# Prompt attention of a hybrid decoder step: softmax weights inside the turning product, three branches added in one bank

## The chip, the cores and the metric

The kernel runs on one core of a Trainium2 chip. The metric is the device time of one launch in microseconds (us). The kernel before takes 1922.9 us, the median of three runs (1920.86 to 1923.11).

## The reference, cut to what matters

The whole kernel computes one step of a two-layer decoder (native sparse attention beside a state-space mixer, then gated linear attention) for a prompt of 1024 tokens and 32 sample tokens. The change lies in the prompt's attention: eight query heads in two key groups, 128 queries at a time, three branches whose outputs are gated and added.

```python
def masked_softmax(s, mask):
    s = jnp.where(mask, s.astype(F32), -jnp.inf)
    m = jnp.max(s, axis=-1, keepdims=True)
    p = jnp.exp(s - m)
    d = jnp.sum(p, axis=-1, keepdims=True)
    return p / jnp.where(d > 0, d, 1.0)
...
    p_c = masked_softmax(jnp.einsum('bqghd,bngd->bghqn', qg, kc) * scale, mask_c)
    o_c = jnp.einsum('bghqn,bngd->bqghd', p_c.astype(vc.dtype), vc)
...
    o_s = jnp.einsum('bghqk,bgqkd->bqghd', p_s.astype(vg.dtype), vg)
...
    o_w = jnp.einsum('bghql,blgd->bqghd', p_w.astype(vw.dtype), vw)
    g = gates.reshape(b, qb, 3, NSA_KV_HEADS, NSA_HG, 1)
    o = g[:, :, 0] * o_c + g[:, :, 1] * o_s + g[:, :, 2] * o_w
...
    o_a = o_a * jax.nn.silu(z_a)
```

With 16 blocks of 64 keys and a top 16, the selected branch is plain causal attention here; the window branch reaches back 512 keys; the compressed branch has 32 keys.

## The kernel before, in words

The stage is the function `block_attn_prompt` (from line 895). It works through eight tiles of 128 queries. A tile has nine units (`attention_units`, line 882): one compressed unit `cmp` for all eight heads, then four units of the selected branch (`br` 0) and four of the window branch (`br` 1), each for one pair of heads `hh` (one head in each key group, `half` 0 and 1). A unit of tile i has i + 1 key blocks of 128 in branch 0 and at most five in branch 1. So there are eight units each of one, two, three and four blocks, twenty of five, and four each of six, seven and eight.

A unit goes through these steps. `scores(n)` (line 1006, TensorE) writes masks and score products into banks 0 to 3. `head_max` (line 1154, VectorE) takes the negated row maximum of each of the two heads, `head_exp` (line 1096, ScalarE) the exponential with the row sum in `den`. `turn` (line 1034, TensorE) transposes each 128x128 block of exponentials into banks 4 and 5, four blocks to a group, and the groups are copied to `p_T_att` by VectorE and ScalarE in turn (lines 1170 and 1110). `values` (line 1057) multiplies with the value rows into bank 6 or 7, one bank for each branch of a tile.

Normalising comes at the end of a branch. `close` (line 1172, VectorE) forms gate / sum for the eight heads; `turn_coef` (line 1045) spreads these coefficients over the transposed layout with eight products against the identity; ScalarE copies them (line 1118); `scale` (line 1188, VectorE) multiplies the branch's bank by them into `o_scaled`; GpSimd (line 1138) adds the three branches and multiplies with the gate path `o_T`.

Each engine runs its instructions in written order and waits on semaphores. TensorE's order is the loop at line 1081: scores of unit n + 1, turnings of unit n, value products of unit n - 1. A unit of more than four blocks uses all of banks 0 to 3, so its scores wait until the exponentials of the preceding unit are read. A turned group waits until the group two before it is copied out of its bank (`wait_copied`, line 968). ScalarE's and VectorE's loops (lines 1120 and 1200) take, for unit n + 1 and unit n alternately, a head's exponential or maximum and a copy of a turned group. Eight times in the stage TensorE also does a modulation product (`mod_job`, line 996), unrelated to attention.

```python
for n in range(len(units)):
    if n + 1 < len(units):
        scores(n + 1)
    turn(n, groups[n])
    if n:
        values(n - 1)
```

## Time and profile before

| | before |
|---|---|
| median of three runs | 1922.9 us |
| the profiled execution | 1922.46 us |
| its span, first to last instruction | 1920.7 us |
| TensorE busy | 1694.1 us (88%) |
| VectorE, ScalarE, GpSimd busy | 710.6, 570.3, 340.9 us |
| mean granted TensorE clock | 0.942 of full |

The span is what the profile covers; the execution's own time is a little longer. A busy share is an average over stages with different limits, so the stage's own rows, further down, say more than this table. In the timeline rows a line gives start, duration, engine, the line of the program, the operation, and what is written from what; "x8" means eight records merged, and a record is one pass of TensorE, of which a float32 product has two.

### The profile page before, as it was taken

The numbers are of one execution on the slowest core, as the hardware profiler recorded it, in microseconds if no ns is written. First come the engines' busy times: TensorE is split into PE (matmuls) and PEld (weight loads), VectorE is DVE, ScalarE is ACT, GpSimd is POOL, SyncE is SP. The second block draws the span as 40 slices with busy tenths as digits, with TensorE's granted clock in tenths as the row PEclk, the third lists the DMA queues.
The fourth block names the chain that finished last, engine by engine and source line by source line (L and its number), as shares of the span: only waits on it lengthen the run. The fifth ranks groups of instructions, "written<-read, shape, count | busy, mean of one in ns | idle before, by whom it ended". The sixth has DMA issues, their size and how long they took to land. (4 is left out here: it accounts for less than half of the span.)

```text
span 1920.7 us, 26264 instructions
## 1 busy us (share of the span) xinstructions
PE 1694.1 (88%) x11141; PEld 1246.4 (65%) x11141; DVE 710.6 (37%) x1189; ACT 570.3 (30%) x1097; POOL 340.9 (18%) x218
## 2 busy tenths in 40 slices
PE   4799678699999879999999858996999999998597
PEld 4345447466666659999988646783667875554385
DVE  2211101145555547660188733321410114444342
ACT  4001110155544443222245522321511111332221
POOL 1021000011100013331278623110000100000142
PEclk8899888799999989999989979997999999998699
DMA  9120282142111001111011262103010110002621
GB/s 335 40 76 1 77 200 68 33 147 80 54 45 45 2 6 44 45 45 45 26 34 34 70 187 87 66 36 117 22 44 23 44 40 5 21 25 68 231 88 60
DMA packets 116488, 130.39 MB, mean 68 GB/s; under 512 B 16614, under 2 KB 88728, under 8 KB 116244
## 3 DMA queue, kind: packets, MB, share of 16 engines
q1 hardware_dynamic: 116020, 128.62, 21.3%
q8 instruction: 88, 1.44, 0.3%
q0 software_dynamic: 352, 0.10, 0.2%
q14 instruction: 28, 0.23, 0.0%
HBM read 107.59 MB, written 23.18 MB: 68 GB/s over the span
## 5 line engine op out<-in xcount | busy, mean ns | idle before, releaser
L154 PE MATMUL banks<-h_T_rest,w_ssd_high 128*128 128x352 f32 x480 | 156.0, 325 | 0.0
L154 PE MATMUL banks<-h_T_high,w_ssd_high 128*128 128x352 f32 x480 | 155.8, 325 | 0.0
L154 PE MATMUL banks<-h_T_high,w_ssd_rest 128*128 128x352 f32 x480 | 155.2, 323 | 0.0
L154 PE MATMUL banks<-w_attn,h_T 128*128 128x408 f32 (+5 forms) x432 | 148.0, 546 | 0.0
L154 PEld LDWEIGHTS banks<-w_attn,h_T 128*128 128x128 f32 (+1 forms) x432 | 73.9, 183 | 73.0 <-issue 55.8
L1165 DVE TENSOR_REDUCE neg_max_att<-banks 128x1 f32<-128x640 f32 (+7 forms) x128 | 88.7, 701 | 83.7 <-PE banks L154 83.4
L154 PE MATMUL banks<-w_qkv,h_T 128*128 128x256 f32 (+1 forms) x576 | 116.4, 381 | 0.5 <-ACT h_T L2274 0.5
L154 PE MATMUL banks<-w_r,h_T 128*128 128x512 f32 (+1 forms) x320 | 116.4, 550 | 0.0
L154 PE MATMUL banks<-h_T,w_qkv 128*128 128x352 f32 x384 | 114.5, 459 | 0.0
L154 PEld LDWEIGHTS banks<-w_qkv,h_T 128*128 128x128 f32 (+1 forms) x576 | 98.3, 181 | 18.9 <-issue 3.9
L154 PE MATMUL banks<-out_even_w_high,mix_high 128*128 128x512 f32 (+1 forms) x216 | 87.7, 406 | 15.8 <-DVE out_even_w_rest L2063 10.9
L154 PEld LDWEIGHTS banks<-h_T,w_qkv 128*128 128x128 f32 x384 | 72.9, 190 | 41.0 <-issue 0.6
L1104 ACT ACTIVATE p_att<-banks,neg_max_att 128x640 f32<-128x640 f32 (+7 forms) x128 | 89.5, 703 | 24.4 <-DVE neg_max_att L1165 23.7
L1042 PE MATMUL banks<-const_f,p_att 128*128 128x128 f32 x544 | 83.3, 285 | 15.1 <-DVE p_T_att L1170 8.3
L154 PEld LDWEIGHTS banks<-h_T_high,w_ssd_rest 128*128 128x128 f32 x480 | 90.9, 189 | 0.0
L154 PEld LDWEIGHTS banks<-h_T_high,w_ssd_high 128*128 128x128 f32 x480 | 90.2, 188 | 0.6 <-issue 0.6
L154 PEld LDWEIGHTS banks<-h_T_rest,w_ssd_high 128*128 128x128 f32 x480 | 90.1, 188 | 0.0
L1042 PEld LDWEIGHTS banks<-const_f,p_att 128*128 128x128 f32 x544 | 57.6, 141 | 47.7 <-issue 14.0
L154 PE MATMUL banks<-out_even_w_rest,mix_high 128*128 128x512 f32 (+1 forms) x216 | 86.4, 400 | 0.0
L154 PE MATMUL banks<-out_even_w_high,mix_rest 128*128 128x512 f32 (+1 forms) x216 | 86.1, 399 | 0.0
L154 PEld LDWEIGHTS banks<-w_r,h_T 128*128 128x128 f32 (+1 forms) x320 | 49.4, 174 | 55.5 <-issue 54.0
L2587 DVE SCALAR_TENSOR_TENSOR gla_state<-gla_state,chunk_decay,banks 128x256 f32<-128x256 f32 x128 | 52.2, 475 | 84.7 <-PE banks L154 84.7
(455 smaller groups left out, 3006.1 us busy)
## 6 DMA issues: line engine op xcount, KB each, us to landing
w_mod_late<-in_w_mod_dram SPq DMA_DIRECT2D x8, 2048.0 KB
w_ssd<-in_w_in_even_dram SPq DMA_DIRECT2D x20, 512.0 KB, 3.9
w_mod_rows<-in_w_mod_dram SPq DMA_DIRECT2D x4, 2048.0 KB, 20.2
w_qkv<-in_w_in_odd_dram SPq DMA_DIRECT2D x8, 1024.0 KB, 5.3
xin<-in_x_prompt_dram SPq DMA_DIRECT2D x8, 512.0 KB, 6.3
page_rows<-in_cache_nsa_dram SPq DMA_DIRECT2D x16, 256.0 KB, 2.7
cmp_w<-in_nsa_cmp_w_dram SPq DMA_DIRECT2D x8, 512.0 KB
silu_z_T<-in_state_ssd_dram SPq DMA_DIRECT2D x8, 512.0 KB, 4.2
```

Source lines behind the costliest of these rows:

```text
L154: return nc.tensor.matmul(out, lhsT, rhs, start=start, stop=stop, skip_group_check=True)
L1042: last = nc.tensor.transpose(e.ps[:, 4 + g % 2, x * P:(x + 1) * P], src, e.ident)
L1104: nc.scalar.activation(p[:, n % 2, g, 0:counts[n] * P], head_scores(n, g), ACT.Exp, bias=neg[:, n % 4, g:g + 1], accum_out=den[:, i % 2, b ...
L1165: nc.vector.tensor_reduce(neg[:, n % 4, g:g + 1], head_scores(n, g), AX.X, ALU.max, negate=True).then_inc(neg_ready, 1)
L2587: nc.vector.scalar_tensor_tensor(S[:, (n + 1) % NS, h, :], S[:, n % NS, h, :], Q.eb[:, h, n:n + 1], e.ps[:, j, x * LV:(x + 1) * LV], ALU.m ...
```

## The change

The softmax weights move into the turning. For each unit VectorE scales an identity matrix by gate / sum of a head (`head_weights`), and the block of exponentials is multiplied by this diagonal matrix in place of the transposition, so that what is copied to `p_T_att` is already weighted. The compressed unit is weighted in place before it is transposed (`cmp_weigh`). The value products of all three branches of a tile are then accumulated in one bank, 6 or 7 by the tile's number, and one VectorE product per tile (`join`) takes it out and multiplies by the gate path. The coefficient products, their copies, the scalings and GpSimd's part go. On TensorE the value products of unit n - 1 now stand ahead of the turnings of unit n.

```diff
                 def turn(n, some):
                     kind, i, br, hh = units[n]
-                    pe.wait_ge(p_ready, heads_done[n])
+                    if kind == "cmp":
+                        pe.wait_ge(cmp_weighted, i + 1)
+                    else:
+                        pe.wait_ge(weights_ready, heads_done[n] - i - 1)
...
-                            src = p[:, n % 2, 0, half * P:(half + 1) * P] if kind == "cmp" else p[:, n % 2, half, b * P:(b + 1) * P]
-                            last = nc.tensor.transpose(e.ps[:, 4 + g % 2, x * P:(x + 1) * P], src, e.ident)
+                            out = e.ps[:, 4 + g % 2, x * P:(x + 1) * P]
+                            if kind == "cmp":
+                                last = nc.tensor.transpose(out, p[:, n % 2, 0, half * P:(half + 1) * P], e.ident)
+                            else:
+                                last = mm(nc, out, p[:, n % 2, half, b * P:(b + 1) * P], weight[:, n % 2, half, :], True, True)
                         last.then_inc(t_done, 1)
-
-                def turn_coef(i, kind):
-
-                    g = closing[i, kind]
-                    pe.wait_ge(coef_ready, 3 * i + kind + 1)
-                    wait_copied(pe, g - 2)
-                    for hh in range(HG):
-                        for half in range(G):
-                            h = half * HG + hh
-                            c = coef[:, i % 2, kind, h:h + 1].broadcast_to([P, HD])
-                            last = mm(nc, e.ps[half * HD:(half + 1) * HD, 4 + g % 2, hh * P:(hh + 1) * P], c, e.ident, True, True)
-                    last.then_inc(t_done, 1)
 
                 def values(n):
                     kind, i, br, hh = units[n]
-                    q = 3 * i + (0 if kind == "cmp" else 1 + br)
-                    bank = 6 + q % 2
-                    if q >= 2 and hh == 0:
-                        pe.wait_ge(o_scaled, q - 1)
+                    bank = 6 + i % 2
+                    if kind == "cmp" and i >= 2:
+                        pe.wait_ge(o_joined, i - 1)
...
                     if n + 1 < len(units):
                         scores(n + 1)
-                    turn(n, groups[n])
                     if n:
                         values(n - 1)
+                    turn(n, groups[n])
...
-            @block.gpsimd
-            def _(pool):
-                link = make_link(pool, e.pool_step, e.pool_n)
-                for i in range(NTP):
-                    o = scaled[:, i % 2, 0, :]
...
-                def close(n):
+                def head_weights(n):
+
+                    kind, i, br, hh = units[n]
+                    d = den[:, i % 2, br, hh::HG]
                     dve.wait_ge(p_ready, heads_done[n])
...
+                    link(nc.vector.reciprocal(d, d))
+                    for g in range(G):
+                        h = g * HG + hh
+                        last = nc.vector.tensor_scalar(weight[:, n % 2, g, :], e.ident, A.gates[:, i, (1 + br) * H + h:(1 + br) * H + h + 1], den[:, i % 2, br, h:h + 1],
+                                                       ALU.mult, ALU.mult)
+                    last.then_inc(weights_ready, 2)
+
+                def cmp_weigh(n):
...
+                    link(nc.vector.tensor_reduce(coef[:, :], ph, AX.X, ALU.add))
+                    link(nc.vector.reciprocal(coef[:, :], coef[:, :]))
...
+                    link(nc.vector.tensor_tensor(coef[:, :], coef[:, :], A.gates[:, i, 0:H], ALU.mult))
+                    nc.vector.tensor_tensor(ph, ph, coef[:, :, None].broadcast_to([P, H, NCP]), ALU.mult).then_inc(cmp_weighted, 1)
+
+                def join(i):
+
+                    dve.wait_ge(pv_done, at["att", i, 1, HG - 1] + 1)
+                    z = A.oT[:, :, i * P:(i + 1) * P]
+                    nc.vector.tensor_tensor(z, e.ps[:, 6 + i % 2, :].rearrange("p (h t) -> p h t", h=HG), z, ALU.mult).then_inc(o_joined, 1)
...
+                    if n + 1 < len(units):
+                        if units[n + 1][0] == "cmp":
+                            cmp_weigh(n + 1)
+                        else:
+                            head_weights(n + 1)
+                    if n in joins:
+                        join(joins[n])
```

TensorE in the kernel before, at the units of seven blocks of the seventh tile. `k_T,q_T` are scores, `const_f,p_att` turnings, `p_T_att,kv_rows` value products, `const_bf` masks:

```order
362 L154 MATMUL banks<-const_bf 128x128 x2
363 L154 MATMUL banks<-k_T,q_T 128x512 x2
364 L154 MATMUL banks<-k_T,q_T 128x384 x2
365 L1042 MATMUL banks<-const_f,p_att 128x128 x14
366 L154 MATMUL banks<-p_T_att,kv_rows 64x128 x14
```

The same place in the changed kernel, where `softmax_weights,p_att` are the turnings:

```order
343 L154 MATMUL banks<-const_bf 128x128 x2
344 L154 MATMUL banks<-k_T,q_T 128x512 x2
345 L154 MATMUL banks<-k_T,q_T 128x384 x2
346 L154 MATMUL banks<-p_T_att,kv_rows 64x128 x14
347 L154 MATMUL banks<-softmax_weights,p_att 128x128 x14
```

The value products moved from behind the 14 turnings to ahead of them, and the turnings became products.

VectorE in the kernel before, two units of the same tile (`neg_max_att` are the maxima of the next unit, `p_T_att` the copies of turned groups):

```order
339 L1165 TENSOR_REDUCE neg_max_att<-banks 128x1
340 L1170 COPY p_T_att<-banks 128x512
341 L1165 TENSOR_REDUCE neg_max_att<-banks 128x1
342 L1170 COPY p_T_att<-banks 128x256
343 L1195 TENSOR_TENSOR o_scaled<-banks,coef_T 128x512
344 L1165 TENSOR_REDUCE neg_max_att<-banks 128x1
345 L1170 COPY p_T_att<-banks 128x512
346 L1165 TENSOR_REDUCE neg_max_att<-banks 128x1
347 L1170 COPY p_T_att<-banks 128x512
```

And in the changed kernel, with the weights of the next unit (`softmax_weights`) behind its maxima and the copies:

```order
433 L1120 TENSOR_REDUCE neg_max_att<-banks 128x1
434 L1125 COPY p_T_att<-banks 128x512
435 L1120 TENSOR_REDUCE neg_max_att<-banks 128x1
436 L1125 COPY p_T_att<-banks 128x256
437 L1132 RECIPROCAL den_att<-den_att 128x2
438 L1135 TENSOR_SCALAR softmax_weights<-const_f,gates,den_att 128x128 x2
439 L1120 TENSOR_REDUCE neg_max_att<-banks 128x1
440 L1125 COPY p_T_att<-banks 128x512
```

The scaling of a whole branch is gone, and a reciprocal with two diagonal matrices came in for every unit.

## Rows read from the trace of the kernel before

**Rows 1.** Busy time by window: stretch, length, engines with instructions, clock, DMA share, GB/s.

```profile
383.00:698.00 315.00, 288.98 (x3310) 206.63 (x3308) 161.17 (x305) 152.86 (x379) 30.47 (x24) 0.99 0.17 58
...
1160.00:1180.00 20.00, 16.04 (x68) 12.98 (x67) 13.90 (x9) 4.83 (x8) 8.18 (x3) 0.96 0.07 27
```

**Rows 2.** Groups by shape, 384 to 700 us: count, busy, mean ns, idle before.

```profile
L1042 PE MATMUL banks<-const_f,p_att 128*128 128x128 f32 x544 | 83.3, 285 | 15.1 <-DVE p_T_att L1170 8.3 <-ACT p_T_att L1110 4.3 <-ACT p_att L1104 2.0
...
L154 PE MATMUL banks<-const_f,coef_att 128*64 128x128 f32 x384 | 25.2, 273 | 0.0
```

**Rows 3.** Timeline of a unit of seven blocks: start, us, engine, line, operation.

```profile
605.49 0.29 PE L154 MATMUL banks<-const_bf 128*128 128x128 bf16 x2
...
607.41 1.09 PE L1042 MATMUL banks<-const_f,p_att 128*128 128x128 f32 x8
...
608.53 0.68 DVE L1170 COPY p_T_att<-banks 128x512 f32<-128x512 f32 x1
...
609.13 1.08 DVE L1165 TENSOR_REDUCE neg_max_att<-banks 128x1 f32<-128x896 f32 x1
...
610.07 1.75 PE L154 MATMUL banks<-p_T_att,kv_rows 128*64 128x128 f32 x28
...
610.45 1.01 ACT L1104 ACTIVATE p_att<-banks,neg_max_att 128x896 f32<-128x896 f32 x1
...
611.75 0.40 PE L154 MATMUL banks<-const_bf 128*128 128x128 bf16 x4
```

**Rows 4.** Timeline of units of four blocks.

```profile
475.77 1.09 PE L1042 MATMUL banks<-const_f,p_att 128*128 128x128 f32 x8
...
477.69 0.19 DVE L1181 RECIPROCAL coef_att<-den_att 128x8 f32<-128x8 f32 x1
...
479.09 1.09 PE L1042 MATMUL banks<-const_f,p_att 128*128 128x128 f32 x8
...
480.22 0.58 ACT L1110 COPY p_T_att<-banks 128x512 f32<-128x512 f32 x1 [1.39 <-PE banks L1042]
...
480.70 0.69 ACT L1104 ACTIVATE p_att<-banks,neg_max_att 128x512 f32<-128x512 f32 x1
...
481.38 0.69 ACT L1104 ACTIVATE p_att<-banks,neg_max_att 128x512 f32<-128x512 f32 x1
481.94 0.21 ACT L1104 ACTIVATION_READ_ACCUMULATOR p_att<-banks,neg_max_att 128x1 f32 x1
```

**Rows 5.** Timeline of the scan: four float32 products of 128x128.

```profile
1039.95 1.06 PE L154 MATMUL banks<-const_f,dt_a 128*128 128x128 f32 x8
...
1040.84 0.38 PE L154 MATMUL banks<-const_bf 128*128 128x512 bf16 x1
```

**Rows 6.** VectorE products with two per-partition operands, by shape.

```profile
L1428 DVE TENSOR_SCALAR conv_acc<-xbc_raw,vectors 128x1024 f32<-128x1024 f32 x12 | 9.8, 813 | 0.4
...
L1429 DVE TENSOR_SCALAR conv_acc<-xbc_raw_samples,vectors 128x32 f32<-128x32 f32 x12 | 3.5, 295 | 0.0
```

**Rows 7.** Timeline of the stage's end.

```profile
692.48 0.91 PEld L154 LDWEIGHTS banks<-const_f,coef_att 128*64 128x64 f32 x16
692.58 1.04 PE L154 MATMUL banks<-const_f,coef_att 128*64 128x128 f32 x16
...
694.36 0.69 DVE L1195 TENSOR_TENSOR o_scaled<-banks,coef_T 128x512 f32<-128x512 f32 x1 [3.58 <-ACT coef_T L1118]
...
696.53 1.26 POOL L1148 TENSOR_TENSOR o_T<-o_T,o_scaled 128x512 f32<-128x512 f32 x1
```

**Rows 8.** Timeline of TensorE: masks at two units of three and of five blocks.

```profile
438.67 0.29 PE L154 MATMUL banks<-const_bf 128*128 128x128 bf16 x2
...
441.35 0.29 PE L154 MATMUL banks<-const_bf 128*128 128x128 bf16 x2
...
577.75 0.40 PE L154 MATMUL banks<-const_bf 128*128 128x128 bf16 x4 [0.52 <-ACT p_att L1104]
...
582.69 0.29 PE L154 MATMUL banks<-const_bf 128*128 128x128 bf16 x2
```

More of the change, by code:

```diff
@@ L901, in block_attn_prompt @@
     at = {u: n for n, u in enumerate(units)}
-    fins = {n: [] for n in range(len(units))}
-    for i in range(NTP):
-        fins[at["att", i, 0, 0]].append((i, 0))
-        fins[at["att", i, 1, 0]].append((i, 1))
-        fins[at["cmp", i + 1, 0, 0] if i + 1 < NTP else len(units) - 1].append((i, 2))
-    closes = {}
-    for i in range(NTP):
-        closes[at["cmp", i, 0, 0]] = (i, 0)
-        closes[at["att", i, 0, HG - 1]] = (i, 1)
-        closes[at["att", i, 1, HG - 1]] = (i, 2)
+    joins = {at["att", i + 1, 0, 0] if i + 1 < NTP else len(units) - 1: i for i in range(NTP)}
     lows, counts, banks, before, small = [], [], [], [], 0
@@ L928, in block_attn_prompt @@
     jobs = {6 + 8 * j: j for j in range(2 * len(LATE_MODS))}
-    groups, slot, engine_of, order_of, totals, closing, job_group = {}, 0, [], [], [0, 0], {}, {}
+    groups, slot, engine_of, order_of, totals, job_group = {}, 0, [], [], [0, 0], {}
     engine_of.append(0)
@@ L942, in block_attn_prompt @@
             order_of.append(totals[eng])
-        for f in fins[n]:
-            closing[f] = len(engine_of)
-            engine_of.append(1)
-            totals[1] += 1
-            order_of.append(totals[1])
         if n in jobs:
@@ L1068, in values @@
                                     last = mm(nc, e.ps[half * HD:(half + 1) * HD, bank, h * P:(h + 1) * P], A.vcd[:, half, h * HD:(h + 1) * HD],
-                                              pT[:, s, half * P:(half + 1) * P], True, True)
+                                              pT[:, s, half * P:(half + 1) * P], h == 0, False)
                             continue
@@ L1073, in values @@
                             last = mm(nc, e.ps[half * HD:(half + 1) * HD, bank, hh * P:(hh + 1) * P], A.kvrow[:, lows[n] + b, v:v + HD],
-                                      pT[:, s, x * P:(x + 1) * P], b == 0, b == counts[n] - 1)
+                                      pT[:, s, x * P:(x + 1) * P], False, br == 1 and b == counts[n] - 1)
                     last.then_inc(pv_done, 1)
@@ L1110, in copy_group @@
                     nc.scalar.copy(pT[:, s, 0:len(blocks) * P], e.ps[:, 4 + g % 2, 0:len(blocks) * P]).then_inc(copied_act, 1)
-                def copy_coef(i, kind):
-                    g, q = closing[i, kind], 3 * i + kind
-                    act.wait_ge(t_done, g + 1)
-                    if q >= 2:
-                        act.wait_ge(o_scaled, q - 1)
-                    nc.scalar.copy(coefT[:, q % 2, :], e.ps[:, 4 + g % 2, :]).then_inc(copied_act, 1)
                 for n in range(-1, len(units)):
@@ L1127, in _ @@
                             head_exp(n + 1, heads[x])
-                    for f in fins[n] if n >= 0 else []:
-                        copy_coef(*f)
                     if n in jobs:
@@ L1170, in copy_group @@
                     nc.vector.tensor_copy(pT[:, s, 0:len(blocks) * P], e.ps[:, 4 + g % 2, 0:len(blocks) * P]).then_inc(copied_dve, 1)
-                def close(n):
-                    i, kind = closes[n]
-                    c = coef[:, i % 2, kind, :]
+                def head_weights(n):
+                    kind, i, br, hh = units[n]
+                    d = den[:, i % 2, br, hh::HG]
                     dve.wait_ge(p_ready, heads_done[n])
-                    if kind == 0:
-                        link(nc.vector.tensor_reduce(c, p[:, n % 2, 0, 0:H * NCP].rearrange("p (h n) -> p h n", h=H), AX.X, ALU.add))
-                        link(nc.vector.reciprocal(c, c))
-                    else:
-                        link(nc.vector.reciprocal(c, den[:, i % 2, kind, :]))
-                    last = nc.vector.tensor_tensor(c, c, A.gates[:, i, kind * H:(kind + 1) * H], ALU.mult)
-                    if kind == 0 and i == 0:
-                        link(last)
-                        last = nc.vector.tensor_scalar(c, c, e.F["valid"], None, ALU.mult)
-                    last.then_inc(coef_ready, 1)
@@ L1188, in scale @@
-                def scale(i, kind):
-                    q = 3 * i + kind
-                    dve.wait_ge(pv_done, at["cmp", i, 0, 0] + 1 if kind == 0 else at["att", i, kind - 1, HG - 1] + 1)
-                    wait_copied(dve, closing[i, kind])
-                    if i >= 2 and kind == 0:
-                        dve.wait_ge(o_joined, i - 1)
-                    nc.vector.tensor_tensor(scaled[:, i % 2, kind, :], e.ps[:, 6 + q % 2, :], coefT[:, q % 2, :], ALU.mult).then_inc(o_scaled, 1)
+                    link(nc.vector.reciprocal(d, d))
```

28 lines of the change are left out of this document (10 added, 18 removed).

## The prediction

> **What bounds the kernel now.** I read the page's summary first and then asked for the busy time of the stretch that the change touches, the prompt attention, from 383 to 698 us of the span. The reader is to see that TensorE is busy for 288.98 of 315.00 us there, at a granted clock of 0.99 (which is nearly all of it at the upper level, 2.4 GHz), while VectorE and ScalarE are each busy for half of it [rows 1]. So TensorE's own work is the main bound, and only 26 us of slack is there to take up additions. The groups by shape say what that work is: 544 turnings of 128x128 and 384 records for the coefficients [rows 2].
>
> The timeline of one unit of seven key blocks (two heads, 14 blocks to turn) shows the rhythm. Masks and scores start at 605.49, the turnings at 607.41, the value products at 610.07 and the next masks at 611.75: a cycle of 6.26 us. Beside TensorE runs a chain: scores, first maximum, copy, second maximum (609.13), second exponential (610.45; with the read of its accumulator it ends about 1.10 us later), and only then may the next scores overwrite the banks, since a unit of more than four blocks fills all four of them. Today this chain and TensorE's work end within 0.2 us of one another [rows 3]. A unit of four blocks has a cycle of 3.32 us (475.77 to 479.09) and has banks to spare [rows 4].
>
> **The price of a turning.** Today a turning is one record, and eight of them end 1.09 us after their start [rows 3]. The new one is an ordinary float32 product of a 128-column stationary block with a 128-column moving matrix. The trace has exactly this shape in the scan: four such products make eight records, which start at 1039.95, end 1.06 us later, and are followed by another instruction at 1040.84 [rows 5]. So a record holds TensorE for 0.89 / 8 = 0.111 us in either case (the busy times for eight agree within 0.03); a turning costs 0.111 us now, a product of the new kind 0.222. The coefficient products bear out the two records: 24 times 8 products stand as 384 records [rows 2]. There are 544 - 16 = 528 turned blocks that change, the 16 of the compressed units staying transposes: 528 x 0.111 = +58.6 us on TensorE. The bounds of one turned block are 0.111 (as now) and 0.222; I take 0.222, as the row has the very shape.
>
> The row shows two records for a float32 product. The Trainium skill (FP8 and Floating Point Precision, TensorE Precision Notes) says that true float32 takes four passes through the array. By that rule a turned block would cost 0.44 us (an estimate by that page and rows 5), and the sum would be that of the fourth case below; the measured row decides for 0.222.
>
> **What goes.** 24 coefficient turnings, eight products each in 16 records of 64 columns. One set loads weights for 0.91 us and is busy for 1.04 us [rows 7]; it holds TensorE for something between, and I take 0.97. 24 x 0.97 = -23.3 us. With them go 24 copies on ScalarE, 24 scalings on VectorE and three operations of GpSimd per tile; none of these had TensorE waiting, except at the very end. There the last coefficient products end at 693.62 and GpSimd's last product at 697.79, 4.17 us later; now one VectorE product out of the bank (0.7 us, as the scaling it replaces) ends the stage: -3.4 us [rows 7].
>
> If only TensorE's work counted, the sum would be 58.6 - 23.3 - 3.4 = +32 us. It isn't all, since both other parts of the change lengthen the chain between units.
>
> **Value products ahead of the turnings.** On VectorE a copy of a turned group stands between the two maxima of the next unit, and on ScalarE a copy stands ahead of each exponential. These copies now stand behind the value products of the preceding unit and behind turnings twice as long, and the exponentials stand behind the copies. The chain for seven blocks, from rows 3 and 5: masks and scores 1.92; values of 14 blocks 1.68; first four blocks turned 0.89; second four, to their end, 1.06 and 0.03 to VectorE; copy 0.60 (608.53 to 609.13); second maximum 1.08; 0.24 to ScalarE (610.21 to 610.45); exponential 1.01, with its read 1.10 (a read ends 0.08 after the exponential, 482.15 against 482.07 in rows 4); about 0.1 back to TensorE. Sum 8.70 us against 6.26: +2.44 us. TensorE's own work in it is 1.92 + 1.68 + 14 x 0.222 + 0.2 = 6.9 us, so it will wait some 1.8 us in each; now it waits 6.26 - 1.92 - 1.68 - 14 x 0.111 - 0.2 = 0.9 us. The four units each of six, seven and eight blocks get this figure: 12 x 2.44 = +29.3 us. For five blocks the same chain, its parts shortened by their columns, has scores of about 1.6, values 1.24, maximum 0.8 and exponential 0.9; depending on which engine copies the first group it comes to 7.1 or 7.5, mean 7.3, against a cycle of 4.94 [rows 8]. That is +2.36; I take +2.2, since now and then a cycle of the kernel before has a late copy in it: 20 units x 2.2 = +44 us.
>
> **The diagonal weights.** For each unit VectorE now takes a reciprocal (0.19) and two products of 128x128 with two per-partition operands. The rows have this operation at 32 columns, 0.295 us, and at 1024, 0.813 us [rows 6]; at 128 columns a straight line gives 0.295 + 96 x 0.00052 = 0.345. Its bounds are 0.295 and 0.813, the rows on either side; the value lies near the first, as 128 columns do. The pair and the reciprocal take 0.88 us and stand behind the exponential and ahead of the turning. In large units the next scores and the values cover them (3.6 us of TensorE's work). In small units (one to four blocks) nothing does: turning waits for weights, weights for the second exponential, exponentials for the copy, the copy for the preceding turning. Four blocks, from rows 4 and 5: turning to its end 0.89 + 1.06 + 0.03; copy 0.48 (480.22 to 480.70); first exponential 0.68; second with its read 0.77; 0.1; weights 0.88; 0.1. Sum 4.99 against 3.32: +1.67, eight units: +13.4 us. Three blocks: about 4.3 against 2.68 [rows 8], +1.6 x 8 = +12.8 us. Units of one and two blocks: chains of 2.8 and 3.7 against 1.4 and 2.0 that the straight line through three and four blocks gives; the true ones are a little longer, so I take +1.5 x 16 = +24 us.
>
> **The sum.** Small units 24 + 12.8 + 13.4 = 50.2; large ones 29.3 + 44 = 73.3. Off it 23.3 for the coefficients (they stood in the cycles beside the ones measured) and 3.4 for the end. Off it also some 10 us for the seven or eight passages through a compressed unit: there only two transposes are turned, so 1.3 us of turning leaves the chain of the next unit each time. The new chain of the compressed unit itself (a 128x256 product of about 0.42 more on VectorE) is within this. Total 50.2 + 73.3 - 23.3 - 3.4 - 10 = +87 us. The profiled execution took 1922.46 us, of which the span is 1920.7; it stands 0.4 us below the median of the runs. So 1922.5 + 87 = 2009 us.
>
> Nothing outside the stage should move: the transfers of modulation weights get more time, the scan starts from weights that are already there. The eight modulation products stood in TensorE's full row; where it now waits they can hide partly, which I leave to the lower part of the range.
>
> **The rivals.**
> TensorE's sum alone decides: engines run further ahead than my chains allow. For it speaks that the banks of small units alternate and that ScalarE and VectorE are half idle [rows 1]; against it that the order on each engine is fixed and copies stand ahead of exponentials in it. It gives 1922.5 + 32 = 1954, and if all 26 us of slack were used, 1928. With 1954 to 1975 as its place, chance 0.12.
> The clock falls: TensorE waits 1.8 us in each large unit. A stretch with 16.04 of 20 us busy has a clock of 0.96, against 0.99 or 1.00 in this stage [rows 1]. After the change the stage would be 79% busy, like that one. If 4 to 8% of 400 us went at the lower level, TensorE's part would grow by up to 25 us: 2015 to 2035. Chance 0.10.
> Four passes: the price of a turning is 0.44 instead of 0.222. Two groups of four stand in each large chain, 8 x 0.222 = 1.78 us more, 57 us for 32 of them, and in the small ones all blocks, 8 x 0.222 x (2 + 4 + 6 + 8) = 36 us: 2009 + 57 + 36 = 2102. The row of the very shape speaks against it [rows 5]. Chance 0.03. The Trainium skill's page on precision, named above, would have it so.
> Faster: a turning with the diagonal keeps its price of 0.111, and the value products fill the waits that TensorE has for copies and exponentials. Then 23.3 + 3.4 us go, and of the 26 us of waits up to 15: 1881 to 1896. It decides for faster as long as a turned block costs less than 0.111 + 26.7 / 528 = 0.16 us and no chain is longer than TensorE's work. Rows 5 speak against the first, rows 3 against the second, as there the chain is already level with the work. Chance 0.03. If only its first half holds, the chains alone remain: less 0.111 x 8 in 32 large chains and 18 us in small ones, 2009 - 28 - 18 = 1963; chance 0.02.
>
> **How the numbers follow.** Forecast 0.70, with its own range of 1988 to 2030, from the hidden modulation products (some 8 us down), weights up to 0.1 us dearer each in 32 small units and tiles' passages that give back nothing (16 us up), and 0.2 us of error in a large cycle (6 us either way); TensorE's sum 0.12, clock 0.10, four passes 0.03, faster 0.03, cheap turning 0.02. The range that holds eight in ten goes from 1983 to 2033. A measurement of this kernel tells 0.2% (3.8 us) from no change. Only the faster rival lies below: faster 0.03, same 0.01, slower 0.96.
>
> **What would show it.** Right: the turnings stand as about 1056 records of the ordinary product with some 0.89 us per four blocks; cycles of about 8.7, 7.3 and 5.0 us for seven, five and four blocks; the stage about 400 us long with TensorE busy some 320 of it; waits of TensorE for exponentials ahead of masks in large units and for the weights in small ones; no GpSimd work in the stage. Wrong: one record for each turned block, cycles near 7 us for seven blocks (then TensorE's sum decides), or a clock under 0.97 in the stage.

## The result, and the profile after the change

The changed kernel takes 2022.0 us (median of four runs, 2016.9 to 2024.0) against 1921.9 us of the kernel before: a ratio of 1.0517, 95% interval 1.0493 to 1.0540. That is 100 us slower where 87 were forecast. All of it is in the prompt attention. The profiled execution has a span of 2022.1 us; from the stage's first transposes to the first cast of the next stage pass 422.5 us, against 317.2 before.

These are the stretches of the stage in the changed kernel and, below, in the kernel before: length, then busy time and count for PE, PEld, DVE, ACT and POOL, then granted clock, DMA share and GB/s.

```profile
381.96:804.45 422.49, 344.93 (x3464) 267.72 (x3464) 201.43 (x461) 140.37 (x354) 0.02 (x1) 0.94 0.13 44
400.00:804.45 404.45, 332.17 (x3368) 258.06 (x3365) 192.93 (x429) 134.72 (x334) 0.02 (x1) 0.95 0.11 38
```

```profile
381.39:698.59 317.20, 290.59 (x3320) 207.98 (x3320) 161.46 (x306) 154.10 (x380) 30.48 (x25) 0.98 0.17 58
400.00:698.59 298.59, 273.63 (x3174) 195.92 (x3173) 153.83 (x281) 144.91 (x349) 30.48 (x25) 1.00 0.15 51
```

The reader is to see two things. The stage grew by 105.3 us while TensorE's busy time grew by 54.3, so half of the loss is waiting: 26.6 us of the stage without TensorE before, 77.6 after. And from 400 us on the clock was 1.00 before and is 0.95 now.

The groups by shape answer to [rows 2 and 6]: instruction, shapes and count, busy time and mean in ns, idle time before them with its releaser.

```profile
L154 PE MATMUL banks<-softmax_weights,p_att 128*128 128x128 f32 x1056 | 142.5, 289 | 22.8 <-DVE softmax_weights L1135 22.8
L1135 DVE TENSOR_SCALAR softmax_weights<-const_f,gates,den_att 128x128 f32<-128x128 f32 x128 | 38.6, 344 | 2.3
```

The 528 turned blocks are 1056 records of the ordinary product, and the operation that makes the weights took 0.344 us (at 128x128 the kernel before has a TENSOR_SCALAR only out of a bank, `h_T<-banks,modulation`, at 0.398). TensorE's waits show where the time stands (waiting instruction, releaser: total, times, longest):

```profile
PE banks L154 <- ACT p_att L1081: 47.0, 29, 2.9
PE banks L154 <- DVE softmax_weights L1135: 22.8, 28, 1.5
```

The first are the masks of large units behind the second exponential, up to 2.9 us each; the second are the turnings of small units behind the weights. Together they are 69.8 us.

The timeline of one unit of seven blocks answers to [rows 3]. Start, length, engine, instruction, and in brackets the idle time before it with what ended it:

```profile
685.35 0.28 PE L154 MATMUL banks<-const_bf 128*128 128x128 bf16 x2 [1.42 <-ACT p_att L1081]
685.56 1.77 PE L154 MATMUL banks<-k_T,q_T 64*128 64x512 f32 x8
687.27 1.75 PE L154 MATMUL banks<-p_T_att,kv_rows 128*64 128x128 f32 x28
688.95 3.55 PE L154 MATMUL banks<-softmax_weights,p_att 128*128 128x128 f32 x28
690.14 0.58 ACT L1087 COPY p_T_att<-banks 128x512 f32<-128x512 f32 x1 [4.85 <-PE banks L154]
690.62 1.01 ACT L1081 ACTIVATE p_att<-banks,neg_max_att 128x896 f32<-128x896 f32 x1
691.04 0.69 DVE L1125 COPY p_T_att<-banks 128x512 f32<-128x512 f32 x1 [2.56 <-PE banks L154]
691.64 1.08 DVE L1120 TENSOR_REDUCE neg_max_att<-banks 128x1 f32<-128x896 f32 x1
692.76 1.01 ACT L1081 ACTIVATE p_att<-banks,neg_max_att 128x896 f32<-128x896 f32 x1 [0.20 <-DVE neg_max_att L1120]
693.66 0.19 ACT L1081 ACTIVATION_READ_ACCUMULATOR p_att<-banks,neg_max_att 128x1 f32 x1
693.91 0.40 PE L154 MATMUL banks<-const_bf 128*128 128x128 bf16 x4 [1.42 <-ACT p_att L1081]
```

Masks at 685.35 and again at 693.91: a cycle of 8.56 us, where 6.26 stood. It is a single chain. Scores and values are done at 688.95; VectorE, though idle for 2.56 us, may start the second maximum only at 691.64, since the copy of the second turned group stands ahead of it; ScalarE's second exponential follows at 692.76, and TensorE waits 1.42 us for it. The first copy on ScalarE waited 4.85 us with two exponentials queued behind it.

A unit of four blocks, to compare with [rows 4], shows the other wait:

```profile
512.53 0.28 PE L154 MATMUL banks<-const_bf 128*128 128x128 bf16 x2
513.79 1.09 PE L154 MATMUL banks<-p_T_att,kv_rows 128*64 128x128 f32 x16
515.55 2.05 PE L154 MATMUL banks<-softmax_weights,p_att 128*128 128x128 f32 x16 [0.67 <-DVE softmax_weights L1135]
517.44 0.28 PE L154 MATMUL banks<-const_bf 128*128 128x128 bf16 x2
```

The cycle is 4.91 us against 3.32, and the turning waits 0.67 us for weights that VectorE can make only when the exponential has ended.

### The profile page after: what moved, and what is told of

Same layout as the page of the kernel before. It is cut to its first block and busy times, and to the rows that moved or that the text cites. A ratio compares the mean times of both kernels' runs of the same rounds, so it can differ in the third digit from the quotient of the medians.

```text
span 2022.1 us, 26562 instructions
## 1 busy us (share of the span) xinstructions
PE 1746.6 (86%) x11285; PEld 1306.0 (65%) x11285; DVE 751.5 (37%) x1344; ACT 556.5 (28%) x1070; POOL 310.3 (15%) x194
## 5 line engine op out<-in xcount | busy, mean ns | idle before, releaser
L154 PE MATMUL banks<-softmax_weights,p_att 128*128 128x128 f32 x1056 | 142.5, 289 | 22.8 <-DVE softmax_weights L1135 22.8
L154 PEld LDWEIGHTS banks<-softmax_weights,p_att 128*128 128x128 f32 x1056 | 128.8, 196 | 38.0 <-DVE softmax_weights L1135 29.7
L1087 ACT COPY p_T_att<-banks 128x512 f32<-128x512 f32 (+1 forms) x80 | 41.9, 524 | 231.9 <-PE banks L154 219.0
L1081 ACT ACTIVATE p_att<-banks,neg_max_att 128x640 f32<-128x640 f32 (+7 forms) x128 | 89.4, 703 | 35.3 <-DVE neg_max_att L1120 35.1
L1125 DVE COPY p_T_att<-banks 128x512 f32<-128x512 f32 (+1 forms) x80 | 48.6, 608 | 101.8 <-PE banks L154 99.2
```

Source lines behind the costliest of these rows:

```text
L154: return nc.tensor.matmul(out, lhsT, rhs, start=start, stop=stop, skip_group_check=True)
L1081: nc.scalar.activation(p[:, n % 2, g, 0:counts[n] * P], head_scores(n, g), ACT.Exp, bias=neg[:, n % 4, g:g + 1], accum_out=den[:, i % 2, b ...
L1087: nc.scalar.copy(pT[:, s, 0:len(blocks) * P], e.ps[:, 4 + g % 2, 0:len(blocks) * P]).then_inc(copied_act, 1)
L1125: nc.vector.tensor_copy(pT[:, s, 0:len(blocks) * P], e.ps[:, 4 + g % 2, 0:len(blocks) * P]).then_inc(copied_dve, 1)
```

## Experiments

All times are medians with their range; the ratio is to the kernel before (1921.7 to 1923.1 us in the batches) with its 95% interval. The stage is read in the profile from the first transposes to the next stage's first cast.

**1. The changed kernel with the turnings ahead of the values again**

```diff
+                    turn(n, groups[n])
                     if n:
                         values(n - 1)
-                    turn(n, groups[n])
```

> The changed kernel with TensorE's old order: turnings of a unit ahead of the value products of the unit before it. Nothing else differs. Theory of the chain (the copies between maxima and exponentials wait behind the value products): a cycle of seven blocks loses the 1.68 us of values from its chain and becomes bound by TensorE at about 6.9 us in place of 8.56; units up to four blocks hardly move, since their chain starts at the turning. In all some 36 us less than the changed kernel: about 1986. Theory of the work (the doubled passes and a lower clock are all there is, order doesn't matter): 2015 to 2025.

Measured: 1978.9 us (1975.5 to 1982.7), ratio 1.0295 (1.0273 to 1.0317); stage 377.4 us. TensorE's wait for the second exponential fell from 47.0 to 13.3 us, and a cycle of seven blocks is 7.08 us where about 6.9 was expected. So the new place of the value products costs 43 us here, and the rest of the change 57 us over the kernel before. The 43 hold what the clock took as well (experiment 7).

**2. The changed kernel with a transposition in place of the weighted product** (the weights are made and waited for, and not applied)

```diff
-    last = mm(nc, out, p[:, n % 2, half, b * P:(b + 1) * P], weight[:, n % 2, half, :], True, True)
+    last = nc.tensor.transpose(out, p[:, n % 2, half, b * P:(b + 1) * P], e.ident)
```

> The changed kernel with each block turned by a transposition against the identity, one record, where it multiplies by the diagonal weights. The weights are still made and waited for but not applied, so the softmax weights of two branches are left out of the result. Theory that the second record costs what the scan's rows say, 0.111 us a block, of which in large units eight blocks and in small ones all stand in the chain: 41 to 46 us less than the changed kernel, about 1978; a seven block cycle of about 7.7 us. If only TensorE's summed work counted: 58 us less, 1964. If the waits swallow it: under 20 us less.

Measured: 1980.5 us (1977.1 to 1986.1), ratio 1.0303 (1.0277 to 1.0330). The second record of each block costs 41.6 us, less than 528 x 0.111 = 58.6: most of it counts, and what falls into waits doesn't. A cycle of seven blocks is 7.61 us, as expected. The granted clock of the stage was 0.91 in this profile against 0.94 in the changed kernel's, so at an equal clock the second record may be worth somewhat more.

**3. The kernel before with the value products ahead of the turnings, and nothing else**

```diff
                     if n + 1 < len(units):
                         scores(n + 1)
-                    turn(n, groups[n])
                     if n:
                         values(n - 1)
+                    turn(n, groups[n])
```

> The kernel before with one edit: value products of the preceding unit ahead of a unit's turnings. Chain theory: a seven block cycle grows from 6.26 to about 1.92 + 1.68 + 1.1 + 0.6 + 1.08 + 0.24 + 1.1 + 0.1 = 7.8 us, small units stay where TensorE has work; some 33 us slower than before, 1955. Theory that order is neutral: 1922, within 4.

Measured: 1976.6 us (1969.4 to 1982.4), ratio 1.0291 (1.0267 to 1.0316), +55 us where +33 was expected. Its timeline, in units of five blocks, shows the same chain as the changed kernel's:

```profile
657.44 0.81 DVE L1165 TENSOR_REDUCE neg_max_att<-banks 128x1 f32<-128x640 f32 x1
658.53 0.79 ACT L1104 ACTIVATE p_att<-banks,neg_max_att 128x640 f32<-128x640 f32 x1
659.47 0.40 PE L154 MATMUL banks<-const_bf 128*128 128x128 bf16 x4 [1.45 <-ACT p_att L1104]
```

The second maximum (657.44) stands behind a VectorE copy, the second exponential behind the maximum, and TensorE waits 1.45 us although its turnings are the cheap ones. The order alone does that. A cycle of seven blocks is 7.63 us, near the expected 7.8. The surplus lies elsewhere: the cycles of five-block units, on which the expectation had put no figure, are 6.2 to 8.0 us against 4.9 to 6.3 in the kernel before. The clock was 0.96 in this stage against 0.98, and the four runs lie in the order of the kernel's mean clock (0.938 with 1969.4, 0.929 with 1982.4).

**4. The changed kernel without weights** (a block is multiplied by the plain identity, and VectorE makes no weights, so that the softmax is not divided by its sum nor gated)

```diff
-    pe.wait_ge(weights_ready, heads_done[n] - i - 1)
+    pe.wait_ge(p_ready, heads_done[n])
...
-    last = mm(nc, out, p[:, n % 2, half, b * P:(b + 1) * P], weight[:, n % 2, half, :], True, True)
+    last = mm(nc, out, p[:, n % 2, half, b * P:(b + 1) * P], e.ident, True, True)
...
-                            head_weights(n + 1)
```

> The changed kernel without the diagonal weights: VectorE makes none, TensorE waits for the exponentials alone and multiplies each block by the plain identity, as a float32 product of two records. The softmax weights of two branches are left out of the result. Chain theory: the 0.88 us of weights leave the chain of the 32 small units only (in large ones the scores and value products cover them): some 27 us less than the changed kernel, 1995, with a four block cycle near 4.1 us and a seven block cycle still at 8.5. Rival: VectorE's added work delays its copies and maxima everywhere: then the large cycles shrink too and it is 1970 or less.

Measured: 1997.8 us (1997.7 to 2003.6), ratio 1.0402 (1.0380 to 1.0424). Making the weights and waiting for them costs 24 us, about the 22.8 us that TensorE waits for them. A cycle of four blocks is 4.18 us in place of 4.91, and one of seven blocks is 8.56 us as in the changed kernel, so the weights cost nothing in the large units and the rival falls.

**5. The changed kernel with maxima and exponentials ahead of the copies**

```diff
-                    for x in range(max(len(mine), len(heads))):
-                        if x < len(heads):
-                            head_max(n + 1, heads[x])
-                        if x < len(mine):
-                            copy_group(mine[x])
+                    for g in heads:
+                        head_max(n + 1, g)
+                    for grp in mine:
+                        copy_group(grp)
```

and the same on ScalarE, with `head_exp`.

> The changed kernel with both maxima of the next unit (VectorE) and both its exponentials (ScalarE) ahead of the copies of turned groups, where they alternate with them. TensorE's order is the changed one. Chain theory: copies no longer stand in the chain from scores to scores, so large units become bound by TensorE: about 6.9 us for seven blocks in place of 8.56, about 5.4 for five in place of 7.3. 12 x 1.7 + 20 x 1.9 = 58 us less than the changed kernel, and what the lower clock took comes back: 1950 to 1962. Rival (the waits are set by something else, such as the price of the turnings alone): under 15 us less, 2010 or more.

Measured: 1949.8 us (1948.8 to 1951.5), ratio 1.0146 (1.0129 to 1.0163): 72 us of the 100 come back. TensorE's waits for the second exponential are 4.7 us instead of 47.0, those for the weights 0.8 instead of 22.8, and its clock is 0.99:

```profile
PE banks L154 <- ACT p_att L1081: 4.7, 3, 2.1
```

A cycle of seven blocks is 7.22 us and most of five are 5.31. The chain was made by the place of the copies, not by a shortage of any engine. The 72 us hold what the clock gives back too: none of the falls that experiment 7 describes is left.

**6. The kernel before with both orders (3 and 5 together)**

```diff
-                    turn(n, groups[n])
                     if n:
                         values(n - 1)
+                    turn(n, groups[n])
...
+                    for g in heads:
+                        head_max(n + 1, g)
+                    for grp in mine:
+                        copy_group(grp)
```

> The kernel before (transpositions, coefficients at the end of a branch) with value products ahead of turnings and both maxima and exponentials ahead of the copies. Chain theory: of the 55 us that the values alone cost there, 40 to 50 come back, as the copies leave the chain: 1925 to 1940. Rival: the order of TensorE costs by itself whatever the others do: 1965 or more.

Measured: 1930.8 us (1929.5 to 1932.5), ratio 1.0042 (1.0026 to 1.0059), inside what the chain theory gave.

**7. The changed kernel with its large waits filled** (eleven needless bfloat16 products of 256 columns behind the turnings of most large units, into a bank that is overwritten)

```diff
+                    pe.wait_ge(o_joined, i)
+                    for x in range(11):
+                        mm(nc, e.ps[:, 6 + (i + 1) % 2, 0:256], e.identb, e.B["cmp"], True, True)
```

> The changed kernel with eleven needless bf16 products of 256 columns (about 1.2 us) behind the turnings of each large unit but a branch's first and those with a modulation product, into the bank that the tile doesn't use, where TensorE waits about 1.4 us for the exponentials. Work on the chain is unchanged. Theory that part of the surplus over the forecast is TensorE's clock, which falls where it waits so long: the granted clock of the stage goes from 0.94 to 0.97 or more and the time falls by 6 to 15 us, to about 2010, although work was added. Theory that the clock has nothing to do with it: 2022, or some us more, since the fillers can only be in the way.

Measured: 2019.9 us (2018.7 to 2021.2), ratio 1.0508 (1.0490 to 1.0525), only 2 us less by the medians where 6 to 15 were expected, with ranges that overlap. The clock of the stage rose to 0.97 as expected. In the two profiles the stage is 417.0 us against 422.5, and what follows rests on these two traces, one of each kernel. First the changed kernel: three stretches with its clock, and the scores of the compressed units that open its sixth and seventh tile.

```profile
587.96:591.96 4.00, 4.00 (x38) 3.63 (x37) 0.85 (x2) 0.00 (x0) 0.00 (x0) 0.63 0.00 0
597.96:601.96 4.00, 2.63 (x10) 1.32 (x10) 1.06 (x4) 0.99 (x2) 0.00 (x0) 0.66 0.02 4
639.96:643.96 4.00, 4.00 (x29) 2.74 (x28) 1.25 (x3) 0.00 (x0) 0.00 (x0) 0.57 0.01 4
...
587.36 1.08 PE L154 MATMUL banks<-k_cmp_T,q_T 64*128 64x32 f32 x16
588.37 1.83 PE L154 MATMUL banks<-p_T_att,kv_rows 128*64 128x128 f32 x20
655.91 1.08 PE L154 MATMUL banks<-k_cmp_T,q_T 64*128 64x32 f32 x16
```

Then the same two places with filled waits, and one filled wait:

```profile
585.26 1.08 PE L154 MATMUL banks<-k_cmp_T,q_T 64*128 64x32 f32 x16
650.31 1.08 PE L154 MATMUL banks<-k_cmp_T,q_T 64*128 64x32 f32 x16
...
685.75 1.36 PE L154 MATMUL banks<-const_bf 128*128 128x256 bf16 x11
687.34 0.40 PE L154 MATMUL banks<-const_bf 128*128 128x128 bf16 x4 [0.22 <-ACT p_att L1090]
```

From the fifth tile to the stage's end the clock of the changed kernel falls to its lower level (1.2 GHz) eight times, for some 3.5 us each, after units in which TensorE waited 1.6 to 2.9 us; values that take 1.31 us elsewhere take 1.83 there (588.37). With filled waits it falls twice. (One more stretch at the lower level, some 10 us from 401 us on, lies in the small tiles of both kernels.) The sixth tile, which held three falls, is 68.55 us long, and 65.05 with the waits filled and no fall; the four small tiles, with the same clock in both, agree within 0.15 us. From the fifth tile to the stage's end the filled kernel is 5.7 us shorter with six falls fewer: about 0.95 us a fall, so about 7.6 us for all eight (an estimate from these two traces). It is the low end, since the needless products cost something themselves: in the stage's last cycle they stand ahead of the last value products, and it is 14.77 us long instead of 13.57. With this 1.2 us added a fall costs 1.15 us, and all eight 9.2. Other kernels bear out that the falls go with the waits: from the fifth tile on the clock fell seven times in experiment 4, which keeps the large waits, once in experiment 1, and not at all in experiment 5. The cycle of a seven-block unit did not change by the filling (8.57 us).

**8. Experiment 5 with exponentials and weights kept as float32r**

```diff
-        p, pT = sb("p_att", [P, 2, G, 1024]), sb("p_T_att", [P, 8, 512])
-        weight = sb("softmax_weights", [P, 2, G, P])
+        p, pT = sb("p_att", [P, 2, G, 1024], F32R), sb("p_T_att", [P, 8, 512])
+        weight = sb("softmax_weights", [P, 2, G, P], F32R)
```

> Maxima and exponentials first as in the run before, and exponentials and diagonal weights kept as float32r, so that a turning with weights is one reduced product instead of two records; its result is less exact. If one record holds TensorE for 0.111 us as a transposition does, 528 x 0.111 = 58 us of work go; the stage then is bound by chains in small units again and gains about 30 us on the run with maxima first: 1925 to 1932, which would be level with the kernel before. If narrow float32r products cost as much as two records: no gain, 1955 to 1960.

Measured: 1913.7 us (1910.8 to 1924.9, ten runs), ratio 0.9969 (0.9950 to 0.9987). It lies 0.3% below the kernel before and 11 us below the range expected; four of its ten runs are at 1920 to 1925. What float32r does to the exactness of the result is not shown here. Each block is one record:

```profile
L154 PE MATMUL banks<-softmax_weights,p_att 128*128 128x128 f32 x528 | 81.3, 288 | 21.2 <-ACT p_T_att L1087 17.0 <-DVE p_T_att L1124 4.0
```

TensorE's turnings now wait 21.2 us for copies out of the two turning banks, its largest wait in the stage; that this is the next limit is not shown.

**9. The kernel before with maxima and exponentials first, turnings still ahead of the values**

```diff
-                        if x < len(heads):
-                            head_max(n + 1, heads[x])
-                        if x < len(mine):
-                            copy_group(mine[x])
+                    for g in heads:
+                        head_max(n + 1, g)
+                    for grp in mine:
+                        copy_group(grp)
```

> The kernel before with one edit: both maxima and both exponentials of the next unit ahead of the copies of turned groups, turnings still ahead of the value products. Theory (the two orders belong together: with turnings first, the third turned group needs the bank of the first, whose copy now stands behind both maxima of the next unit, and the value products wait for it too): the copies become late for TensorE, some 1.0 to 1.3 us in each of the 32 large units, 1950 to 1970 us. Rival (copies between the maxima are a cost in any order, and taking them out of the chain always helps): 1905 to 1920 us.

Measured: 1982.8 us (1972.9 to 1985.9), ratio 1.0290 (1.0262 to 1.0319): the edit that gave 72 us in experiment 5 costs 60 here, more than its theory had (28 to 48). The granted clock of the stage is 0.93 in this profile against 0.98 in the kernel before, which may be part of the surplus; no run separates it. The rows show the third turned group behind a copy, which stands behind the maximum:

```profile
639.46 1.08 DVE L1164 TENSOR_REDUCE neg_max_att<-banks 128x1 f32<-128x896 f32 x1
640.46 0.68 DVE L1169 COPY p_T_att<-banks 128x512 f32<-128x512 f32 x1
641.20 0.66 PE L1042 MATMUL banks<-const_f,p_att 128*128 128x128 f32 x4 [1.77 <-DVE p_T_att L1169]
```

```profile
PE banks L1042 <- ACT p_T_att L1110: 37.7, 22, 3.1
PE banks L1042 <- DVE p_T_att L1169: 18.4, 13, 2.0
```

**10. Experiment 5 with the turnings first**

```diff
+                    turn(n, groups[n])
                     if n:
                         values(n - 1)
-                    turn(n, groups[n])
```

> The changed kernel with maxima and exponentials ahead of the copies (as the run that gave 1950) and with the turnings ahead of the value products again. Theory (the orders belong together): 25 to 40 us slower than 1950, so 1975 to 1990, about as slow as with the old copies and the turnings first (1979). Rival (the value products' place costs the same whatever the copies' place is): some 40 us faster than 1950, so about 1910.

Measured: 1984.8 us (1981.4 to 1987.0), ratio 1.0322 (1.0305 to 1.0339): 35 us slower than experiment 5, as the theory had it.

**11. Experiment 5 with transpositions** (as in 2, the weights not applied)

```diff
-    last = mm(nc, out, p[:, n % 2, half, b * P:(b + 1) * P], weight[:, n % 2, half, :], True, True)
+    last = nc.tensor.transpose(out, p[:, n % 2, half, b * P:(b + 1) * P], e.ident)
```

> The changed kernel with maxima first and each turned block a transposition, one record, in place of the weighted product; the weights are made and waited for and not applied. If the whole gain of the float32r version (1914) over 1950 is the second record of each block, this one is level with it, 1908 to 1918. If float32r products have a price of their own, or the clock took part of it, the two differ by more than 5 us.

Measured: 1910.1 us (1905.2 to 1914.6), ratio 0.9927 (0.9904 to 0.9951). It lies 3.6 us below the float32r version with overlapping ranges, so a float32r product of this shape costs TensorE what a transposition costs, within what these runs can tell. The rows agree; here are eight turned blocks in experiment 8 and in this one:

```profile
603.68 1.11 PE L154 MATMUL banks<-softmax_weights,p_att 128*128 128x128 f32 x8
```

```profile
595.56 1.09 PE L1034 MATMUL banks<-const_f,p_att 128*128 128x128 f32 x8
```

**Taken together** (us):

| | values last, copies between | values ahead, copies between | values last, copies last | values ahead, copies last |
|---|---|---|---|---|
| kernel before | 1921.9 | 1976.6 (3) | 1982.8 (9) | 1930.8 (6) |
| weights, two records | 1978.9 (1) | 2022.0 (the change) | 1984.8 (10) | 1949.8 (5) |
| weights, one record | | 1980.5 (2) | | 1910.1 (11), 1913.7 (8) |

In both of the first two rows neither half of the new order pays alone. Moving the values alone costs 55 us in the first row and 43 in the second. Moving the copies alone costs 61 in the first; the 6 of the second don't stand clear of the two kernels' ranges (1975.5 to 1982.7 and 1981.4 to 1987.0). Moving both costs 9 in the first row and gives back 29 in the second. With the values last, TensorE turns a group and needs its copy for a later group and for the values, so late copies make it wait. In the second row they take away as much as they add: from experiment 1 to 10 TensorE's waits for weights fall from 19.1 to 3.0 us and those for the second exponential from 13.3 to 4.7, while waits for copies come in with 29.9. With the values ahead, a copy has a whole unit's time, and then the maxima must stand early. The change took one half of the new order.

## Why the prediction came out as it did

**The price of a turning: right.** Two records a block, 1056 of them, 28 in 3.55 us. The second record is worth 41.6 us alone and 39.7 with the copies out of the way; the rival that took only the second record away was sized at 28 + 18 = 46, and experiment 2 ran at a lower clock.

The four-pass rival was put wrongly. A filled wait shows eleven products of 256 bfloat16 columns busy for 1.36 us, so such a product holds TensorE for at most 0.124 us, and one float32 record of 128 columns holds it for 0.111. A float32 record of 128 columns thus costs about as much as 256 bfloat16 columns, and the two records of a product as much as 512. The Trainium skill's sentence on four passes (FP8 and Floating Point Precision, TensorE Precision Notes) agrees with that; the mistake was to take a record for one pass, as the explanation of the timeline rows ahead of the prediction does too, and to double the price once more.

**The weights: right, the pair a little too dear.** One takes 0.344 us against the 0.345 interpolated, but two back to back take 0.60:

```profile
685.53 0.60 DVE L1135 TENSOR_SCALAR softmax_weights<-const_f,gates,den_att 128x128 f32<-128x128 f32 x2
```

With the reciprocal that starts at 685.33 this is 0.80 us instead of 0.88. The 28 us for 32 small units stand against 24 measured.

**The cycles: right, a little too long.** 8.56 us against 8.70 for seven blocks, mostly 7.14 to 7.34 against 7.3 for five (8.7 where the clock falls), 4.91 against 4.99 for four, 4.04 to 4.14 against 4.3 for three. The 2.44 us that stood for six, seven and eight blocks alike are 2.2 to 2.4, 2.3 and 2.6. In the seven-block chain the step from the second maximum to the exponential was 1.12 us instead of 1.32.

**The stage's end: right.** The last value products end at 802.95, VectorE's product at 803.69, 0.74 us later; before it was 4.17 [rows 7]:

```profile
801.64 1.31 PE L154 MATMUL banks<-p_T_att,kv_rows 128*64 128x128 f32 x20
803.00 0.69 DVE L1155 TENSOR_TENSOR o_T<-banks,o_T 128x512 f32<-128x512 f32 x1 [0.83 <-PE banks L154]
```

**Where 18 us were missed: the passages and the clock.** The sum for the stage was +87 and it grew by 105.3. From one compressed unit's scores to the next, the four small tiles grew by 33.1 us; my terms give 34.7 for them. From the fifth tile to the end it grew by 72.2, where my terms give 53. The failed terms lie there, and the first is the "some 10 us for the seven or eight passages through a compressed unit". Here are the masks that open four successive cycles around the compressed unit of the seventh tile, first of the changed kernel and then of the kernel before:

```profile
655.70 0.28 PE L154 MATMUL banks<-const_bf 128*128 128x128 bf16 x2 [1.94 <-ACT p_att L1081]
662.82 0.28 PE L154 MATMUL banks<-const_bf 128*128 128x128 bf16 x2 [0.39 <-ACT p_att L1078]
668.88 0.28 PE L154 MATMUL banks<-const_bf 128*128 128x128 bf16 x2 [0.57 <-ACT p_att L1081]
676.78 0.28 PE L154 MATMUL banks<-const_bf 128*128 128x128 bf16 x2 [1.42 <-ACT p_att L1081]
```

```profile
582.69 0.29 PE L154 MATMUL banks<-const_bf 128*128 128x128 bf16 x2
586.86 0.28 PE L154 MATMUL banks<-const_bf 128*128 128x128 bf16 x2
593.15 0.29 PE L154 MATMUL banks<-const_bf 128*128 128x128 bf16 x2
599.22 0.29 PE L154 MATMUL banks<-const_bf 128*128 128x128 bf16 x2
```

The three cycles are 7.12, 6.06 and 7.90 us against 4.17, 6.29 and 6.07. The middle one gives back what I said. But I priced eight units in a tile, and a tile has nine cycles: the first, which carries the compressed unit's scores, also holds the values of the window unit before the last and the doubled turnings of the last one, and the compressed exponential stands behind their copy. In the four large tiles these first cycles grew by 2.78, 2.23, 2.95 and 2.39 us, 10.4 in all, and I had them at nothing. All three cycles of the four passages grew by 21.7 us; my terms, with their share of the 10 us and of the coefficients, have about 6, and six of the eight falls of the clock lie in them (5.7 to 6.9 us by experiment 7). That leaves 9 to 10 us as the error of this term, which the forecast's own range had as "tiles' passages that give back nothing (16 us up)".

The second is the clock. My text said that a clock under 0.97 in the stage would count as wrong, and it is 0.94, 0.95 from 400 us on. The rival that had it fall was right on the fact and on its cause, the waits in the large units (filled, they leave two falls of eight), and about right at the low end of its price: 0.95 to 1.15 us for each of eight falls, 7.6 to 9.2 us of the 18 (an estimate from two traces). The measured time lies where that rival had it (2015 to 2035), but at most about half of the way there is the clock's. I had put it beside the chains as another case, when it is one of their consequences. The clock also answers for the 344.9 us that TensorE is busy where I had said some 320: in experiment 5, whose stage has a clock of 0.99 and as much work, it is 324.7. The remaining 1 to 2 us can't be told from the estimates. That the measured time is 13 us above the forecast and not 18 is in part luck: 4 us came back behind the stage, where no term had them.

**Nothing outside the stage should move: not quite.** What follows the stage took 1217.7 us against 1222.1. Removing GpSimd's part is not the cause: it is gone in experiments 5 and 11 too, and they have 1222.0 there. What differs is TensorE's clock. At one place of the scan it is 0.68 over 16 us before (964 to 980 us) and 1.00 after (1067 to 1083 us), and the same 32 products stand so, before and after:

```profile
966.23 6.58 PE L154 MATMUL banks<-x_dt,decay_matrix 128*128 128x64 f32 x32 [1.80 <-DVE decay_matrix L1779]
```

```profile
1070.12 3.79 PE L154 MATMUL banks<-x_dt,decay_matrix 128*128 128x64 f32 x32 [1.80 <-DVE decay_matrix L1742]
```

That place gives 4.9 us, the first 10 us behind the stage (clock 0.56 before, 0.83 after) 2.0, and some 2.5 are lost again later. What puts the clock at another level there is open. The difference hides 4 us of the stage's loss: 87 + 18 - 4 is the 101 us by which the spans differ.

**TensorE's sum as the bound: wrong, as said,** but experiment 5 shows what it would have taken: with the copies out of the chain the time is 1949.8, beside the 1954 that the sum of TensorE's work alone gives. TensorE's busy time in the stage grew by 34.1 us there, where 58.6 - 23.3 = 35.3 were added up.

## What to carry to other kernels

When work is moved ahead on one engine, list what each in-order queue beside it will now hold back, above all copies that stand between two steps of a chain; the order of the producing engine and the place of the copies are one decision, and one half without the other cost 43 to 61 us in three of four cases here. Folding a scaling into a transposition is not free: a float32 product is two records where a transposition is one, 40 us for 528 blocks, and float32r brings it back to one. Price every cycle of a loop, the odd one at its turn as well.

## What the runs showed of the hardware

In the changed kernel TensorE's clock fell to 1.2 GHz eight times for some 3.5 us, after units in which TensorE waited 1.6 to 2.9 us, and eleven needless products in most of the large waits left two falls of the eight (experiment 7). A fall cost about 1 us in this stage, an estimate from one trace of each kernel. A float32r product with 128 moving columns is one record and costs what a transposition of float32 costs (1913.7 against 1910.1 us for the whole kernel, 1.11 against 1.09 us for eight of them).
